# A conditioned decoder trunk on eight cores: plain f32 weights instead of split f32r weights, and a reordered opening

### What is the reference?

```python
mod = silu(c) @ w_ada + b_ada            # 1024 x 6144: shift, scale, gate of the mixer and of the MLP
h = rms_norm(x, g_mix) * (1 + sc_m) + sh_m
u_val, u_glu, u_rec, u_y = split(h @ w_in + b_in)          # 4 x 512 columns
ga = u_val * sigmoid(u_glu)
ya = silu(layer_norm(causal_dwconv(ga, width 31)))         # group A
cb = causal_dwconv(u_rec, width 4)
hb = rg_lru(cb)                                            # gates, then h[t] = a[t] h[t-1] + b[t]
yb = hb * gelu(u_y)                                        # group B
x = x + gt_m * (concat[ya, yb] @ w_out)
h2 = rms_norm(x, g_ffn) * (1 + sc_f) + sh_f
x = x + gt_f * (square(relu(h2 @ w_up)) @ w_down)          # 1024 -> 4096 -> 1024
y = rms_norm(x, g_final)
```

### What was edited?

The split is gone: no `w_hi`, `w_lo`, `hx`, and every matmul takes the f32 piece as it was loaded against f32 activations, once per tile. GpSimd keeps only small work. The weight ring has 11 slots of 1 MB.

The recurrent products of the first two channel blocks no longer wait for the norm: they use x times the scale alone, tile by tile as x arrives, and the root of the mean square multiplies the product when it leaves PSUM. The shift becomes a bias vector multiplied by the same weights. The first four strips up treat the MLP's norm in the same way.

`w_ada` is streamed 1 MB at a time against a 32-column operand that holds c in two columns; each of four column groups of the array makes a quarter of the outputs. The width-31 taps run on the 128 prompt positions only, and the sample's 8 positions are computed by multiply and reduce: one step for the state, one for the new values. Order of work on every engine and the tap counts are new. The opening has dummy matmuls (`warm`).

```diff
         def split_low(eng, i):
-            eng.wait_ge(hi_done, i + 1)
-            return eng.tensor_tensor(raw_at(i, low=True), raw_at(i), hi_at(i).bitcast(F32), ALU.subtract)
...
-                act.activation(hi_at(i), raw_at(i), ACT.Copy).then_inc(hi_done, 1)
...
-                for at, k in enumerate(order):
-                    w_high, w_low = weights(n, k)
-                    x_both, x_high = operand(k0 + k)
-                    mm(ps[:, bank(s), 0:2 * width].rearrange("p (h t) -> p h t", h=2), w_high, x_both,
-                       start=(k0 + at == 0), stop=False)
-                    last = mm(ps[:, bank(s), 0:width], w_low, x_high, start=False, stop=(k0 + at == of - 1))
+                for at, k in enumerate(order):
+                    last = mm(ps[:, bank(name), 0:width], piece_at(n)[:, k * P:(k + 1) * P], operand(k0 + k),
+                              start=(k0 + at == 0), stop=(k0 + at == of - 1))
...
+            def rec_m(j, k, strips=range(NC)):
+                pe.wait_ge(w_in[k // W_PART], 16)
+                for c in strips:
+                    last = mm(ps[:, NC * j + c, 0:CH], rec_at(j, k), h_full[:, k, c * CH:(c + 1) * CH], start=(k == 0), stop=(k == KD - 1))
...
+                last = dve.tensor_tensor(rec[:, b, at:at + n], ps[:, src, 0:n], rs[:, i * CH:i * CH + n], ALU.mult)
...
-                for k in range(KD):
-                    at = slice(k * P, (k + 1) * P)
-                    mm(row_at(p), c_split[:, k, :], hi_at(i, 2)[:, :, at], start=(k == 0), stop=False)
-                    last = mm(row_at(p)[0:2, :], c_split[:, k, 0:2], raw_at(i, 2, low=True)[:, :, at], start=False,
-                              stop=(k == KD - 1))
+            def ada(s):
+                b, k = s // KD, s % KD
+                pe.wait_ge(*loaded(LOADS.index(load_of((MOD, s)))))
...
+                for j in range(GROUPS):
+                    last = mm(ps[32 * j:32 * j + 32, ADA_BANK, :], c_pad[:, k, :], ada_at(s)[:, ADA_N * j:ADA_N * (j + 1)],
+                              start=(k == 0), stop=(k == KD - 1))
...
-                    w, win, out = col("caw", k * J + i), ga[:, i, k:k + OWN_A], conv_a[:, i, :]
+                    w, win, out = col("caw", k * J + i), ga[:, i, k:k + OWN], conv_a[:, i, 0:OWN]
...
+            def sample_conv():
...
+                own(dve.tensor_tensor(products, win, w, ALU.mult))
+                own(dve.reduce_sum(new, products, axis=mybir.AxisListType.X))
+                dve.tensor_tensor(out, out, new, ALU.add).then_inc(smp_done, 1)
...
-                dve.tensor_tensor(f, t_lo[:, p % 3, :, :], ps[:, bank(s):bank(s) + 2, 0:MY], ALU.add).then_inc(freed_u, 1)
                 dve.wait_ge(freed_u, p + 1)
-                dve.scalar_tensor_tensor(out=f, in0=f, scalar=0.0, in1=f, op0=ALU.max, op1=ALU.mult).then_inc(f_done, 1)
-                for n in next_pieces(strip_count(s)) + next_pieces(strip_count(s + 1)):
-                    lo(n)
-                if p > 0:
-                    square_low(p - 1)
+                t = t_up[:, p % 3, :, :]
+                dve.tensor_tensor(ff[:, 2 * p:2 * p + 2, :], t, t, ALU.mult).then_inc(f_done, 1)
```

More of the change, by code:

```diff
@@ L65 @@
 PIECES = P_DOWN + N_DOWN
[L67 to L84, removed]
@@ L102 @@
[L102 to L105, removed]
+ADA_W = 2 * D
+GROUPS = 4
+ADA_N = ADA_W // GROUPS
+SH_N = D // GROUPS
+M_GTM, M_SCF, M_SHF, M_GTF = (KD * i for i in range(4))
+SQ_ORDER = (2, 0, 1)
+TURNED = P
+SCALE, SHIFT, MOD, WMM = "scale", "shift", "w_ada", "w_mm"
@@ L126, in slots, with trunk @@
     return out
[L130 to L140, removed]
+SLOT_OF = slots(SLOTS)
+TAP_LIST = [(k, i) for pair in ((0, 1), (2, 3)) for k in range(KA) for i in pair]
+SQ = 3
+W_PART = 4
+SHIFT_AT = 6
+WARM = (28, 2, 3, 4)
+def trunk(nc, xt, x_last, c2, par_0, par_d, w_first, w_ada, w_mm, w_gates, y, tail_a, tail_b, h_last):
     ctx = ExitStack()
@@ L217, in trunk @@
[L217 to L220, removed]
+        xc = sb("xc", [P, J, MY])
+        sq_a = sb("sq_a", [P, J, MY])
+        rstd = sb("rstd", [P, MY])
+        mx = sb("mx", [P, KD, MY])
+        sq_x = sb("sq_x", [P, KD, MY])
+        late = shared([("t_up", [P, 3, 2, MY]), ("h2", [P, KD, MY]), ("h2_raw", [P, KD, MY + 2]), ("ff", [P, NF, MY])],
+                      [("h_full", [P, KD, TOK + 2])])
@@ new lines, in rec_at, with half_at, loaded, in_parts @@
+        def rec_at(j, k):
+            at = 2 * SLOT_OF[LOADS.index((WMM, P_REC // 2))][0] + k // 4
+            first = j * (D // 2) + k % 4 * P
+            return raw[:, at, first:first + P]
+        def half_at(step):
+            return raw[:, 2 * SLOT_OF[LOADS.index(load_of(step))][0] + step[1] % 2, :]
+        def loaded(q):
+            s = SLOT_OF[q][0]
+            return raw_in[s], 16 * sum(1 for r in range(q + 1) if SLOT_OF[r][0] == s and not in_parts(r))
+        def in_parts(q):
+            return LOADS[q] == (WMM, P_REC // 2)
@@ L377, in _ @@
+            tile(6)
+            tile(7)
+            load(LOADS.index(load_of((SHIFT, 0))))
+            load(LOADS.index(load_of((SHIFT, 2))))
+            load(LOADS.index(load_of((SHIFT, 4))))
+            load(LOADS.index(load_of((SHIFT, 6))))
+            sp_.dma_start(par[:, PAR_FIRST:N_PAR], par_d).then_inc(par_in, 16)
+            for q in range(KD + 1, KD + 3):
                 load(q)
-            for i in range(KD // 2):
-                sp_.dma_start(h_full[:, 2 * i:2 * i + 2, 0:A0], xt[:, 2 * i:2 * i + 2, 0:A0]).then_inc(x_in[i], 16)
@@ L380, in _ @@
[L380 removed]
+            sp_.dma_start(wg[:, :, :, :], w_gates).then_inc(wg_in, 16)
+            for q in range(KD + 3, 2 * KD):
                 load(q)
[L382 to L387 removed]
@@ L554, in _ @@
+            row_of(0)
+            row_of(1)
+            act.wait_ge(x_in[0], 16)
+            for c in range(NC):
+                at = slice(c * CH, (c + 1) * CH)
+                ins = act.activation(sq[:, 0, at], h_full[:, 0, at], ACT.Square)
+                ins.then_inc(sq_part if c < NC - 1 else sq_done, 1)
+            square_of(1)
+            row_of(2)
+            square_of(2)
+            row_of(3)
+            square_of(3)
             own(act.activation(sp[:, 0, :], col("lam", 0, J), ACT.Abs))
@@ new lines, in _, with root_of, shifted @@
+            square_of(5)
+            row_of(6)
+            square_of(6)
+            row_of(7)
+            square_of(7)
+            def root_of(i):
+                c = SQ_ORDER[i]
+                act.wait_ge(sq_mm, i + 1)
+                root(rs[:, c * CH:(c + 1) * CH], ps[:, NORM_BANK, 0:CH], rs_done)
+            def shifted():
+                for k in range(KD):
+                    act.wait_ge(ha_times, k // (KD // 2) + 1)
+                    if k == 0:
+                        act.wait_ge(shift_done, 1)
+                    at = h_a[:, k, 0:OWN_A - TB]
+                    act.activation(at, at, ACT.Identity, bias=h_full[:, k, TOK:TOK + 1]).then_inc(ha_done, 1)
@@ new lines, in _ @@
+            sigmoid(1)
+            gate_out(0, 0)
+            sigmoid(2)
+            sigmoid(3)
+            decay(0)
+            gate_out(0, 1)
+            gate_out(1, 0)
+            decay(1)
+            rec_bias(2)
+            gate_out(1, 1)
+            gate_out(2, 0)
+            rec_bias(3)
+            gate_out(2, 1)
+            decay(2)
+            row(1)
+            gate_out(3, 0)
+            decay(3)
+            gate_out(3, 1)
+            gelu(0)
+            gelu(1)
+            gelu(2)
@@ new lines, in _ @@
+            sample_state()
+            own_tokens()
+            shifts()
+            for i in range(NC):
+                evict(0, i)
+            for i in range(NC):
+                evict(1, i)
+            rec_biases()
+            conv_b(0)
+            glu(0)
+            conv_b(1)
+            glu(1)
+            mask(0)
+            taps(12)
+            glu(2)
+            taps(15)
+            glu(3)
+            mask(2)
+            taps(19)
+            evict(2, 0)
+            taps(15)
@@ L1052, in _ @@
+            evict(2, 1)
+            recur(0)
+            evict(2, 2)
+            taps(12)
+            conv_b(2)
+            evict(3, 0)
+            recur(1)
+            evict(3, 1)
+            evict(3, 2)
+            taps(13)
+            conv_b(3)
+            taps(9)
+            recur(2)
+            mod_out(1)
+            sample_conv()
+            recur(3)
             dve.wait_ge(own_done, J)
             dve.wait_ge(gelu_done, J)
-            dve.tensor_tensor(yb[:, J - 1, :], h_own[:, J - 1, :], gel[:, J - 1, :], ALU.mult).then_inc(yb_last, 1)
@@ new lines, in scale @@
+            def scale(i):
+                pe.wait_ge(*loaded(LOADS.index(load_of((SCALE, i)))))
+                if i >= 1:
+                    pe.wait_ge(sc_done, i)
+                for n in range(2):
+                    for j in range(GROUPS):
+                        k = 2 * j + n
```

(295 more changed lines are left out.)

1284 lines of the change are left out of this document (501 added, 783 removed).

### Where does the old version spend its time?

How to read it: one execution, slowest core, us unless ns; L and a number is a source line. 1 busy time by engine, 2 the same in 40 slices (tenths; PEclk the granted TensorE clock), 3 DMA queues, 4 the chain that set the end, 5 groups by cost and what they waited for, 6 DMA issues and landing times.

```text
span 462.8 us, 7401 instructions; the slowest of 8 cores (457.4 to 462.8 us)
## 1 busy us (share of the span) xinstructions
PE 337.8 (73%) x2236; PEld 297.0 (64%) x2236; DVE 389.5 (84%) x492; ACT 243.9 (53%) x363; POOL 254.6 (55%) x133
## 2 busy tenths in 40 slices
PE   0756759656960999197945596766998888899994
PEld 0534548645850787086723386646998888899994
DVE  0589977999999999999998559669799999888852
ACT  2736439764830295182990692464664656455521
POOL 1675556666791269734194375526466565566620
PEclk9889859995995799789895777985899999999998
DMA  7999995520330252205281534651677666686001
GB/s 204 337 331 324 329 288 188 183 85 6 129 146 0 91 184 91 91 1 181 92 331 34 181 120 154 207 183 66 199 262 266 200 257 205 241 270 208 1 1 50
DMA packets 16006, 77.74 MB, mean 168 GB/s; under 512 B 3808, under 2 KB 5984, under 8 KB 7264
## 3 DMA queue, kind: packets, MB, share of 16 engines
q1 hardware_dynamic: 15680, 77.05, 48.7%
q10 hardware_dynamic: 288, 0.22, 0.3%
HBM read 76.57 MB, written 0.70 MB: 167 GB/s over the span
## 4 chain that ended last, share of the span: by engine, by line
DVE 42%; PE 26%; issue 17%; ACT 11%; DMA 2%; DVEq 1%; POOL 0%; ACTq 0%; POOLq 0%
PE ps L1212 14%; DVE ff L1119 7%; DVE w_lo L290 5%; PE ps L1214 5%; DVE conv_a L947 4%; ACT w_hi L520 4%; DVE h_full L885 3%; DVE hx L892 3%; DMA h_full<-xt 2%; DVE sc_m L850 2%; DVE cb L972 2%; PE ps L1188 2%; PE ps L1189 2%; DVE m L1002 1%; DVE h_full L855 1%
## 5 line engine op out<-in xcount | busy, mean ns | idle before, releaser
L290 POOL TENSOR_TENSOR w_lo<-raw,w_hi 128x1024 fp32r<-128x1024 f32 x76 | 209.2, 2764 | 139.8 <-ACT w_hi L520 139.6
L520 ACT ACTIVATE w_hi<-raw 128x1024 fp32r<-128x1024 f32 x120 | 119.7, 1047 | 9.4 <-PE ps L1214 6.8
L290 DVE TENSOR_TENSOR w_lo<-raw,w_hi 128x1024 fp32r<-128x1024 f32 x44 | 78.0, 1782 | 12.7 <-ACT w_hi L520 12.5
L1212 PE MATMUL ps<-a,w_hi 128*128 128x272 f32 x256 | 66.5, 354 | 8.9 <-DVE t_sum L1128 6.3
L1188 PE MATMUL ps<-w_hi,c_split 128*4 128x256 f32 x192 | 53.7, 310 | 13.2 <-DVE w_lo L290 11.2
L1212 PE MATMUL ps<-ff,w_hi 128*128 128x272 f32 x256 | 61.8, 338 | 2.0 <-DVE ff L1119 1.4
L1212 PEld LDWEIGHTS ps<-a,w_hi 128*128 128x128 f32 x256 | 51.0, 199 | 10.6 <-issue 10.6
L947 DVE SCALAR_TENSOR_TENSOR conv_a<-ga,par,conv_a 128x166 f32<-128x166 f32 x120 | 57.4, 538 | 0.0
L1212 PEld LDWEIGHTS ps<-ff,w_hi 128*128 128x128 f32 x256 | 48.3, 189 | 2.3 <-issue 2.3
L1189 PE MATMUL ps<-w_lo,c_split 128*2 128x256 f32 x176 | 48.8, 309 | 0.0
L1214 PE MATMUL ps<-a,w_lo 128*128 128x136 f32 x208 | 48.7, 234 | 0.0
(11 more groups left out here) (173 smaller groups left out, 740.0 us busy)
## 6 DMA issues: line engine op xcount, KB each, us to landing
raw<-w_mm SPq DMA_DIRECT2D x38, 1024.0 KB, 5.1
raw<-w_ada SPq DMA_DIRECT2D x22, 1024.0 KB, 5.7
raw_m<-w_mm SPq DMA_DIRECT2D x6, 1024.0 KB, 5.1
h_full<-xt SPq DMA_DIRECT2D x4, 866.0 KB, 14.7
raw_m<-w_ada SPq DMA_DIRECT2D x2, 1024.0 KB, 8.5
h_full<-xt SPq DMA_DIRECT2D x1, 664.0 KB, 9.4
x_own<-xt SPq DMA_DIRECT2D x1, 544.0 KB, 12.9
y<-h SPq DMA_DIRECT2D x2, 272.0 KB, 2.2
```

What stands on the lines that cost most here:

```text
L290: return eng.tensor_tensor(raw_at(i, low=True), raw_at(i), hi_at(i).bitcast(F32), ALU.subtract)
L520: act.activation(hi_at(i), raw_at(i), ACT.Copy).then_inc(hi_done, 1)
L1212: mm(ps[:, bank(s), 0:2 * width].rearrange("p (h t) -> p h t", h=2), w_high, x_both, start=(k0 + at == 0), stop=False)
```

### How fast was the old version?

| | before |
|---|---|
| time, median of 3 runs | 469.17 us (468.29 to 469.34) |
| span of the profiled execution, slowest core | 462.8 us (its own time was not recorded) |
| TensorE matmul busy | 337.8 us (73%), 2236 instructions |
| VectorE busy | 389.5 us (84%), 492 instructions |
| ScalarE / GpSimd busy | 243.9 us (53%) / 254.6 us (55%) |
| DMA | 77.74 MB, mean 168 GB/s |
| mean granted clock of TensorE, cores 0 to 7 | 0.858 to 0.871 |

### Faster or slower?

Run time went down by 36.7%.

The new kernel takes 296.7 us where the old one takes 469.2: the ratio is 0.633 (95% interval 0.630 to 0.636). The prediction was 306 us.

A forecast was written before the change was run, and what follows sets the result against it. The prediction took splitting, not products, to bound the kernel. Opening 40, mixer 105, layer norm 10, output projection and norm 20, MLP 121 and tail 6 gave 302 us; 6 more outside, less a little, made 306 us, range 284 to 334.

The forecast's parts named there:

- The claim that splitting, not products, is the bound: Whole kernel: up to about 310 us VectorE and short waits on splits alternate; TensorE is full only in the strips down.
- The sum for the mixer: After the opening VectorE leads: taps, recurrences, small convolutions, eviction, GLU and sample, given as 105 us.
- up to 40 us, half of it hidden: Conditioning: the four column groups may run one after the other, adding this TensorE work, half behind VectorE; sets upper bound.
- The sum: Whole span: 40 + 105 + 10 + 20 + 121 + 6 = 302 us.
- the final norm: End of the kernel, after the MLP: a tail of 6 us.
- What lies outside the span: Time beyond the span: 6 us more, less a little, taking 302 us to 306 us.
- The f32 product at the price of the f32r pair: MLP strips: one f32 product replaces two matmuls per tile, still at 236 ns; extra streaming may hide behind weight loads.
- The predicted 121 us: Both MLP halves: 512 tiles x 236 ns, where the old chain was taken as about 147 us (310 to 457).
- The opening: 40 us predicted: Start: x, scale columns and first weights, 9.2 MB at 323 GB/s, 28 us; with start and last tile about 40.
- those that the prediction listed (37, 30, 17 and 18 us): VectorE in the mixer: 124 taps 37; four recurrences 30; small convolutions 17; eviction, GLU and sample 18.
- the step that VectorE leads in the mixer: After the opening, VectorE's work sets the mixer's length, 105 us.
- The rival with f32 products that do not overlap their weight loads: Every tile costs twice 454 ns, the MLP alone 465 us, the whole about 650 us; chance of slower 0.03.

### Why was the prediction right, and where its steps were off?

The time of 296.7 us lies in the range of 284 to 334 us and 9 us below the predicted 306. This is how the old kernel's span became the new one's (median span of a core, one part of the change after the other):

| kernel | median span, us | less by, us |
|---|---|---|
| the old kernel | 459.9 | |
| the old kernel with the splitting of weights and activations taken out alone | 372.6 | 87 |
| the new kernel with the conditioning's column groups one after the other and the first recurrent products behind the norm | 368.6 | 4 |
| the new kernel | 293.9 | 75 |

Of the last 75 us the column groups cost 57 when undone alone and the early recurrent products 27, so they overlap by some 10. The spans fall by 166 us, the times by 172.5: in the later comparisons the old kernel took 465.6 us and not 469.2.

**The main cause.** Two parts of nearly equal size. One is the split. The old kernel's TensorE was idle for 125 of 462.8 us, and with the splitting alone removed the kernel took 376.9 us instead of 465.6, with TensorE idle for 28 of 375.8 us. The longest waits of the old TensorE by what ended them, then those of the kernel without the split:

```profile
PE ps L1277 <- DVE cb L974: 17.7, 2, 16.6
PE ps L1277 <- ACT m L672: 13.9, 2, 10.4
PE ps L1314 <- DVE gel L1009: 12.6, 1, 12.6
PE ps L1199 <- ACT ada_row L531: 12.1, 4, 6.0
...
PE ps L1188 <- DVE w_lo L290: 11.2, 4, 4.8
```

```profile
PE ps L1127 <- ACT sq L532: 16.6, 1, 16.6
PE ps L1109 <- ACT ada_row L512: 5.0, 2, 4.5
```

(Each row: us in total, times, longest.) So only a small part of the waiting was for a half of a weight itself, 11.2 us in the largest such row. Larger waits were for VectorE and ScalarE steps of the recurrence and the conditioning. The kernel without the split has the same steps and hardly waits for them: the split's work on these two engines (389.5 and 243.9 us busy with it, 134.8 and 106.1 without) had delayed them. The other part, 75 us, is TensorE's own: the conditioning in four column groups at once, and recurrent products while x arrives. By stage (spans, start of each from the chain of waits):

| stage | before | split alone taken out | after |
|---|---|---|---|
| start to the layer norm's first product | 248.7 | 198.2 | 148.5 |
| layer norm, output projection, MLP norm | 72.6 | 51.1 | 20.3 |
| strips up and down | 136.1 | 120.0 | 120.2 |
| final norm and store | 5.4 | 6.5 | 6.5 |

**The claim that splitting, not products, is the bound: half the story.** With the split gone, products were the bound at once: TensorE was busy 93% of 375.8 us. The other 80 us of span came from TensorE's own work, 347.8 us down to 280.5, and 13 us less idle time. I had priced no such step. The sum for the mixer counted VectorE only and gave TensorE's conditioning as a risk of "up to 40 us, half of it hidden". In the old kernel without its split, 24 pairs of pieces took 3.54 us each on TensorE, 85 us; in the new kernel all conditioning products together take 15.0 + 5.2 + 3.9 = 24 us.

**The sum: right in total by errors that cancel.** Measured against predicted, the opening was 14 us longer, the mixer 10 shorter, layer norm to MLP norm 10 shorter, the strips 1 shorter and the final norm half a microsecond longer: 295.5 of span where 302 stood. What lies outside the span was 1.5 us where the sum had 4: in single executions of either kernel the time is 1.5 to 1.7 us above the longest span, and the 6 us between 469.2 and 462.8 were taken from different executions. That a sum with two terms off by a third came within 9 us is in part luck.

**The f32 product at the price of the f32r pair: right.** I took 236 ns per tile for one f32 matmul of 136 columns, since it shows as two instructions and might hide its extra streaming behind weight loads. The strips up and down took 120.2 us for 512 tiles, 235 ns each over the whole stage and 232 inside a strip (59.5 us for 256). The predicted 121 us holds. Whether the products' streaming hides behind the weight loads or the other way round is not shown: the weight loads are busy 59.4 of the same 59.5 us. The gain in this stage does not: I gave its length in the old kernel as 147 us, from 310 on, but the chain of its products starts at 321.3, so the stage took 136.1 us and the gain was 16 us, not 26 (counted from its first product at 315.1 it is 22). The Trainium skill, "FP8 and Floating Point Precision", section "TensorE Precision Notes", says that true FP32 takes four passes through the array; by that, the trace agrees: 4 x 136 columns at the full clock of 2.4 GHz are, as an estimate, 227 ns, and 232 were measured.

**The opening: 40 us predicted, 53.6 measured.** I summed the 9.2 MB of loads at 323 GB/s and added a last tile. The loads were not the limit: the first product started at 14.7 us, and from there 48 products of 344 columns at about 580 ns, 28 us, with six of the scale rows and the first shift products and sums of squares between them fill TensorE to 53.6 us. This term counted loads and left these products out. Holding later loads back did not move the start (14.5 us) or the time (297.9 us).

**The mixer: 105 us predicted, about 95 measured** (53.6 to 148.5). The taps cost what was said: 34.1 us for 120 where 37 us stood for all 124. The rest of VectorE's items were taken too dear: those that the prediction listed (37, 30, 17 and 18 us) add up to 102 and not 105, and VectorE was busy 85.3 us. In the long part VectorE is busy 70.9 of 72.5 us, but so is TensorE with 70.4, and more work on TensorE there shows in the time, as the column groups undone show. So the step that VectorE leads in the mixer was half right.

**Layer norm, output projection and norm: 30 us predicted, 20.3 measured.** The first strips up take x before its norm and TensorE multiplies through the norm's chain (8.9 of 9.5 us busy from 168.8 to 178.3); I had left that out. That this is the reason is read from the trace, no kernel undid it.

**Column groups: the risk did not come, and I had priced it too low.** The risk was that the four column groups run one after the other, for up to 40 us of TensorE work, half of it hidden. Four products to four column groups take 0.94 us together, 234 ns each, one after the other 892 ns each. The serial version had 63 us more work and cost 57, nearly all visible, since TensorE has little idle time to hide it in. The Trainium skill, "TensorEngine Tiling (Array Packing)", section "Tiling Modes", states that tiles, among them four of 128 x 32, operate independently and can run matmuls in parallel. The trace agrees, with a factor of 3.8 at 512 columns, 3.6 at 256 and 3.0 at 128.

**The rival with f32 products that do not overlap their weight loads** (about 650 us) needed 900 ns per tile; 232 were measured.

### What carries over to other kernels?

When a change removes an engine's work from the chain, price the next engine in the same stage before giving out the gain: here half of the gain came only because TensorE's own work shrank and moved too. A skinny stationary operand should be spread over column groups, and a norm that is one factor per token should be applied when the product leaves PSUM, so that TensorE can start with the first tile. Splitting f32 into f32r parts buys nothing at 136 columns: the pair took 236 ns, the plain f32 product 232.

### What did the runs show of the hardware?

- The same taps of 166 columns on VectorE took 538 ns on average with 229 us of GpSimd subtractions in the kernel and 380 ns with these removed; the scan of 1035 columns took 3732 and 2306 ns on average. Within the old kernel, two scans took 4.4 us each, at 187.3 and 235.7 us, just after GpSimd had begun two subtractions (187.0 and 235.5); the one at 216.5 us, when GpSimd had ended its own at 216.4, took 2.30. The Trainium skill, "SBUF — State Buffer", section "SBUF: two separate sides", tells of a port pair that GpSimd and VectorE take exclusively for a whole instruction when the VectorE instruction has two SBUF inputs and the GpSimd instruction reads SBUF; these rows agree with it.
- An idle opening costs twice. With the products held back, the granted clock was 0.54 over 30 us, 16 scale products took 1.11 us instead of 0.57, and TensorE had 9 us more busy time. In the new kernel, with dummy matmuls in front and products for each tile, the clock was 1.00 from the start. That the dummy matmuls are needed for it is not shown: the old kernel without its split has none, and its clock over the first 58 us is 1.00 too.
- In column groups, a row's mean per instruction (596 ns) tells nothing of the rate: 128 instructions were busy for 15.0 us together. Busy time over count is the number to use, here 117 ns per instruction.
